# Values of the sparse heads in three rounded terms, their remainders on VectorE, and transposes one product sooner at two seams

**Profiler page.** How to read it: one execution, slowest core, us unless ns; L and a number is a source line. 1 busy time by engine, 2 the same in 40 slices (tenths; PEclk the granted TensorE clock), 3 DMA queues, 4 the chain that set the end, 5 groups by cost and what they waited for, 6 DMA issues and landing times.

```text
span 2216.5 us, 26341 instructions
## 1 busy us (share of the span) xinstructions
PE 2207.5 (100%) x10092; PEld 1833.4 (83%) x10092; DVE 1594.2 (72%) x2208; ACT 1158.5 (52%) x1615; POOL 18.7 (1%) x20
## 2 busy tenths in 40 slices
PE   9999999999999999999999999999999999999998
PEld 7888888888888888888888888888888888888887
DVE  7777675788878888544566778757887888884444
ACT  7556674654454544443574546556545454544443
POOL 0000000000000000000030000000000000000000
PEclk9999999999999999999999999999999999999999
DMA  9554555677777777676656753457777677766664
GB/s 337 185 171 158 183 174 188 218 233 223 238 227 228 229 228 236 198 228 199 192 174 180 264 161 105 142 164 238 228 241 233 222 228 232 237 218 201 193 194 153
DMA packets 128429, 459.00 MB, mean 207 GB/s; under 512 B 14800, under 2 KB 17104, under 8 KB 127536
## 3 DMA queue, kind: packets, MB, share of 16 engines
q1 hardware_dynamic: 127888, 456.65, 65.1%
q0 software_dynamic: 128, 0.49, 0.1%
q10 hardware_dynamic: 288, 0.18, 0.0%
HBM read 443.72 MB, written 2.10 MB: 201 GB/s over the span
## 4 chain that ended last, share of the span: by engine, by line
PE 99%; DMA 0%; DVE 0%; SPq 0%; ACT 0%; issue 0%; DVEq 0%; ACTq 0%
PE bank L623 98%; PE bank L789 0%; PE bank L803 0%; DMA raw<-in_mem 0%; PE bank L830 0%; PE bank L932 0%; DVE x L1483 0%; PE bank L779 0%; PE bank L925 0%; PE bank L926 0%; PE bank L927 0%; PE bank L930 0%; PE bank L929 0%; DVE lo L1330 0%; ACT hi L1020 0%; ACT h L1074 0%
## 5 line engine op out<-in xcount | busy, mean ns | idle before, releaser
L1330 DVE TENSOR_TENSOR lo<-raw,hi 128x1024 fp32r<-128x1024 f32 x774 | 943.8, 1224 | 501.6 <-ACT hi L1020 495.4
L623 PE MATMUL bank<-hi,h 128*128 128x512 f32 x3904 | 1226.7, 392 | 0.5 <-ACT h L1074 0.5
L1020 ACT ACTIVATE hi<-raw 128x1024 fp32r<-128x1024 f32 x774 | 815.0, 1059 | 775.7 <-PE bank L623 749.1
L623 PEld LDWEIGHTS bank<-hi,h 128*128 128x128 f32 x3904 | 732.6, 188 | 152.9 <-ACT h L1074 1.0
L623 PE MATMUL bank<-lo,h 128*128 128x512 f32 x1952 | 759.9, 389 | 0.0
L623 PE MATMUL bank<-hi,mid 128*128 128x512 f32 x1408 | 433.6, 389 | 0.0
L623 PEld LDWEIGHTS bank<-lo,h 128*128 128x128 f32 x1952 | 366.7, 188 | 73.9
L623 PEld LDWEIGHTS bank<-hi,mid 128*128 128x128 f32 x1408 | 264.3, 188 | 54.7
L623 PE MATMUL bank<-lo,mid 128*128 128x512 f32 x704 | 273.9, 389 | 0.0
L623 PE MATMUL bank<-hi,o 128*128 128x512 f32 x512 | 164.4, 394 | 0.0
L1581 DVE STREAM_TRANSPOSE cv<-mf 32x256 f32<-32x256 f32 x352 | 153.4, 436 | 6.5
(11 more groups left out here) (253 smaller groups left out, 1186.2 us busy)
## 6 DMA issues: line engine op xcount, KB each, us to landing
raw<-in_gate SPq DMA_DIRECT2D x176, 512.0 KB, 3.8
raw<-in_up SPq DMA_DIRECT2D x176, 512.0 KB, 3.6
raw<-in_down SPq DMA_DIRECT2D x176, 512.0 KB, 4.1
raw<-in_in SPq DMA_DIRECT2D x136, 512.0 KB, 4.0
raw<-in_out SPq DMA_DIRECT2D x64, 512.0 KB, 3.6
taps<-in_taps SPq DMA_DIRECT2D x44, 512.0 KB, 5.1
raw<-in_mem SPq DMA_DIRECT2D x30, 512.0 KB, 4.2
st<-st SPq DMA_DIRECT2D x22, 448.0 KB
```

The lines of the kernel that those rows point to most:

```text
L623: return mm(out, lhsT, rhs, start=first, stop=last, skip_group_check=True)
L1020: act(hi[k][:, 0:w], raw[k][:, 0:w], ACT.Copy).then_inc(hi_done, 1)
L1330: tt(lo[k][:, 0:w], raw[k][:, 0:w], hi[k][:, 0:w].bitcast(F32), ALU.subtract).then_inc(lo_done, 1)
```

**Timings so far.**

| | before |
|---|---|
| median of 3 runs | 2218.72 us (2218.61 to 2218.84) |
| the profiled execution | 2218.26 us, span 2216.5 us |
| TensorE (PE) busy | 2207.5 us (100%), 10,092 matmuls |
| VectorE (DVE) busy | 1594.2 us (72%) |
| ScalarE (ACT) busy | 1158.5 us (52%) |
| chain that ended last | PE 99% |
| stretch of heads 1340 to 1380 us | PE 40.00, DVE 33.17, ACT 24.83 of 40 us, PEclk 1.00 |

**Reference program.**

```python
o_cmp = jnp.einsum('bghtc,bcgd->btghd', p_c, v_cmp)      # compressed blocks
o_s   = jnp.einsum('bghtm,bgtmd->btghd', p_s, vg)        # selected blocks (values vs)
o_w   = jnp.einsum('bghts,bsgd->bthd', p_w, vwin)        # window (values vw)
o = gates[..., 0:1] * o_cmp + gates[..., 1:2] * o_sel + gates[..., 2:3] * o_win
attn = jnp.concatenate([o_mix, o_mem], axis=-1) @ w_o[i]
x = x + rmsnorm(attn, norm_g[i, 1])
h = rmsnorm(x, norm_g[i, 2])                             # the seam to the FFN
f = conv_ffn(h, w_gate, w_up, conv_w, conv_b, w_down)
```

**Patch.** The 256-column products of a head's probabilities with the first 128 tokens' values were f32 products; each becomes three rounded products (rounded by rounded, the values' remainder by rounded, rounded by the probabilities' remainder). VectorE splits the values once (`v0split`), and forms the probabilities' remainders (`rests`) inside the next head's `nsaA`, between the two sets of maxima, where the small subtraction on `pct` goes too. ScalarE's copy of bank 7 becomes two copies. In `first_feed` the last product of the second piece goes behind the transposes.

```diff
+    do(at("qb", 1), "v0split", on="dve")
...
-                        rest(0, i, n + i)
+                        rest(0, i, n + i, (0, 1) if i == 0 else (0,))
                     turn_first(f, 1)
+                    rest(0, 1, n + 1, (1,))
...
             def nsaB(hd):
                 pe_.wait_ge(np_ready, hd + 1)
-                take(6, npt_dve, hd + 1)
+                take(6, npt_dve, 2 * hd + 1)
...
-                take(7, npt_act, 3 * hd + 3)
+                take(7, npt_dve, 2 * hd + 2)
...
-                pe_.wait_ge(npt_act, 3 * hd + 3)
-                pe_.wait_ge(npt_dve, hd + 1)
+                pe_.wait_ge(npt_act, 4 * hd + 4)
+                pe_.wait_ge(npt_dve, 2 * hd + 2)
                 if hd == 0:
+                    pe_.wait_ge(v0_done, 1)
...
-                add(O[:, 0:T], v1[:, 0, vs], pts[:, 0:T], True, False)
+                for i, (v, pt) in enumerate(((vs, pts), (vw, ptw))):
+                    add(O[:, 0:T], v0h[:, v], pt[:], i == 0, False)
+                    add(O[:, 0:T], v0l[:, v], pt[:], False, False)
+                    add(O[:, 0:T], v0h[:, v], ptl[:, i, :], False, False)
                 for t in range(2):
                     add(O[:, half(t)], vcmp[t][:, g, :], pct[:, :], False, False)
-                add(O[:, 0:T], v1[:, 0, vw], ptw[:, 0:T], False, False)
-                add(O[:, P:T], v1[:, 1, vs], ptw[:, T:T + P], False, False)
-                add(O[:, P:T], v1[:, 1, vw], ptw[:, T + P:2 * T], False).then_inc(pv_ready, 1)
+                add(O[:, P:T], v1[:, 1, vs], ptx[:, 0:P], False, False)
+                add(O[:, P:T], v1[:, 1, vw], ptx[:, P:T], False).then_inc(pv_ready, 1)
...
-                act(ptw[:], B[7][:, :], ACT.Copy).then_inc(npt_act, 1)
+                act(ptw[:], B[7][:, 0:T], ACT.Copy).then_inc(npt_act, 1)
+                act(ptx[:], B[7][:, T:2 * T], ACT.Copy).then_inc(npt_act, 1)
...
                 ts(nb[:, 5:8], mxs[:, 5:8], GUARD, -SCALE, ALU.max, ALU.mult).then_inc(nb0_ready, 1)
+                if hd:
+                    rests(hd - 1)
                 dve.wait_ge(ns_ready, 2 * hd + 2)
...
+            def v0split():
+                dve.wait_ge(kept, 2 * where_v + 2)
+                finish(copy(v0h[:], v1[:, 0, :]))
+                tt(v0l[:], v1[:, 0, :], v0h[:].bitcast(F32), ALU.subtract).then_inc(v0_done, 1)
+
+            def rests(hd):
+                dve.wait_ge(npt_act, 4 * hd + 2)
+                low = pct[0:P // 2, :]
+                tt(low, B[6][0:P // 2, T:T + P], low.bitcast(F32), ALU.subtract)
+                tt(ptl[:, 0, :], B[6][:, 0:T], pts[:].bitcast(F32), ALU.subtract).then_inc(npt_dve, 1)
+                dve.wait_ge(npt_act, 4 * hd + 4)
+                tt(ptl[:, 1, :], B[7][:, 0:T], ptw[:].bitcast(F32), ALU.subtract).then_inc(npt_dve, 1)
+
             def nsaB(hd):
-                dve.wait_ge(npt_act, 3 * hd + 2)
-                low = pct[0:P // 2, :]
-                tt(low, B[6][0:P // 2, T:T + P], low.bitcast(F32), ALU.subtract).then_inc(npt_dve, 1)
+                if hd == HEADS - 1:
+                    rests(hd)
```

More of the change, by code:

```diff
@@ L316, in schedule @@
     stage("qc", at("qc") + 4, "q2", rope=4)
-    base = at("qa", 4)
+    do(at("qb", 1), "v0split", on="dve")
     for g in range(MEM_HEADS):
@@ L375, in build @@
             ("vh", [P, T], F32R), ("ve", [P, T], F32)])
+        _, v0h = region([("vcmp_front", [P, GROUPS, P], F32R), ("v0h", [P, W], F32R)])
         mem_d, = region([("mem_d", [P, 4, T], F32)])
@@ L405, in build @@
         shadow = [("o_b", [P, DT, 2, T], F32R), ("memT_b", [P, DT, T], F32)] + [(n + "_b", s, d) for n, s, d in common]
-        (v1, cosf, sinf, ropeD, w2, pe, ps0, ps1, psc, pts, ptw, G, vcmp1, pct, pcr) = region(
+        (v1, cosf, sinf, ropeD, w2, pe, ps0, ps1, psc, pts, ptw, ptx, G, vcmp1, pct, pcr) = region(
             shadow + [("v1", [P, 2, W], F32), ("cosf", [P, 2, P], F32), ("sinf", [P, 2, P], F32),
@@ L409, in build @@
                       ("pe", [P, 2, CMP_LEN], F32), ("ps0", [P, 2, P], F32), ("ps1", [P, 2, T], F32),
-                      ("psc", [P, P], F32), ("pts", [P, T], F32), ("ptw", [P, W], F32),
+                      ("psc", [P, P], F32), ("pts", [P, T], F32R), ("ptw", [P, T], F32R), ("ptx", [P, T], F32),
                       ("G", [P, HEADS, 6], F32), ("vcmp1", [P, GROUPS, P], F32R), ("pct", [P, P], F32R),
                       ("pcr", [P, 2, NC + 1], F32)])[len(shadow):]
+        ptl, = region(shadow + [("v1_d", [P, 2, W], F32), ("cosf_d", [P, 2, P], F32), ("sinf_d", [P, 2, P], F32),
+                                ("ropeD_d", [P, 2, 2, W], F32), ("ptl", [P, 2, T], F32R)])[len(shadow) + 4:]
+        v0l, = region(shadow + [("v0l", [P, W], F32R)])[len(shadow):]
         row2, = region(shadow + [("v1_c", [P, 2, W], F32), ("row2", [P, D], F32)])[len(shadow) + 1:]
@@ L452, in build @@
         hid_evac, hidT_done, hexp_done, hs_done = sem("hid_evac"), sem("hidT_done"), sem("hexp_done"), sem("hs_done")
-        cmpm_done, cmp_done, pad_done = sem("cmpm_done"), sem("cmp_done"), sem("pad_done")
+        cmpm_done, cmp_done, pad_done, v0_done = sem("cmpm_done"), sem("cmp_done"), sem("pad_done"), sem("v0_done")
         ang_done, sin_done, cos_done, trig_done = sem("ang_done"), sem("sin_done"), sem("cos_done"), sem("trig_done")
@@ L531, in feed_of @@
             return 1 + (c.last >= PLAN.at("g0.0")) + (c.last >= PLAN.at("kcvc")) + (c.last >= PLAN.at("g1.0"))
+        where_v = [v[0] for v in PLAN.direct].index("vsvw")
         block = ctx.enter_context(nc.Block())
@@ L714, in rounded, with rest @@
                         add(B[c.banks[t]][:, :], u, lo[k][:, q * W:(q + 1) * W], False, False)
-                def rest(t, p, n):
+                def rest(t, p, n, qs=(0, 1)):
                     k = n % RING
-                    for q in range(2):
+                    for q in qs:
                         m = add(B[c.banks[t]][:, :], h[:, 2 * p + q, 1, half(t)], hi[k][:, q * W:(q + 1) * W], False,
@@ L1700, in _ @@
                     "stickC": stickC, "conv": conv, "rxturn": rxturn, "turnmid": turnmid, "gateup": gateup, "midlo": midlo, "gatesT": gatesT,
-                    "windows": windows, "hidT": hidT, "cmp": cmp, "pad": pad, "nsaA": nsaA, "nsaS": nsaS, "nsaB": nsaB, "nsaC": nsaC}
+                    "windows": windows, "hidT": hidT, "cmp": cmp, "pad": pad, "v0split": v0split, "nsaA": nsaA, "nsaS": nsaS, "nsaB": nsaB, "nsaC": nsaC}
             for n in range(-LEAD, TICKS):
```

**Outcome.** Run time stayed within half a per cent, up by 0.19%.

| | before | after |
|---|---|---|
| median | 2218.76 us (2218.24 to 2220.1, 16 runs) | 2223.06 us (2222.64 to 2223.89, 16 runs) |
| ratio to before | | 1.0019, 95% interval 1.0012 to 1.0025 |
| the profiled execution's span | 2216.5 us | 2221.3 us |
| from the first to the last head's transposes | 1326.5 to 1433.1, 106.6 us | 1326.9 to 1438.2, 111.3 us |

What follows compares the result with a forecast made beforehand. TensorE was taken to bound the whole span, so only what shortens or stalls its stream counts. The terms -0.4 - 1.2 + 2.5 were stated as about +0.8 us, giving 2219.4 us, range 2216.0 to 2223.0.

Steps and rivals of the forecast that it cites:

- The wait that would appear: In tight heads TensorE would wait for ScalarE's fourth exponential, held back by the delayed second bias, about 0.65 us.
- The price of a subtraction: Two added 256-column subtractions per head on VectorE, between the two maxima, would take 0.42 us each.
- TensorE's saving: Per head, two f32 value products become three rounded ones each: nothing to 0.13 us saved, taken as 0.1; 1.2 in all.
- The seams: At two seams the transposes start one product, about 0.23 us, earlier, shortening a 0.5 us wait: at most 0.4 us saved.
- The stall: TensorE waiting on the delayed exponential in three to four tight heads and seven loose ones: about 2.5 us added.
- The total: Sum over seams and heads, -0.4 - 1.2 + 2.5, stated as about +0.8 us; predicted time 2219.4 us.
- VectorE's one split of the values: Before the heads, VectorE splits the values once; claimed to cost little, with no size given.
- same: The outcome that the kernel's time would be neither faster nor slower; chance 0.74, against 0.13 each for faster and slower.

**Why the kernel became slower, and where the prediction was right and wrong.**

The main cause is the place of VectorE's remainders in the chain from head to head. Between the two sets of maxima they hold back the second bias by 0.86 us; ScalarE's fourth exponential waits for that bias, TensorE for that exponential (it frees bank 4 for the products with the values), and the end of the exponentials, the scaling and the head's output come late after it. With the same instructions put behind the second bias the kernel took 2218.21 us instead of 2223.06; with the remainders alone, and the old f32 products, it took 2223.79. So neither VectorE's amount of work nor the rounded products made it slower.

- **The wait that would appear: right.** The prediction counted only what shortens or stalls TensorE's stream and named the wait for the fourth exponential as the stall. It came: 2.7 us in four early heads, the longest 0.7 (0.65 had been forecast for one head). The Trainium skill, page "PSUM — Partial Sum Buffer", section "PSUM bank collisions raise a hardware error", asks for semaphores by bank and quadrant, or more simply by bank, not by address; this kernel guards bank 4 as a whole. No run here tests what two engines in one bank do, and a guard by address would have held these products too: the exponential reads columns 0 to 127 of the bank, and the first products write columns 0 to 255.
- **The price of a subtraction: right.** The rows before had 0.42 us for a 128x256 subtraction out of a bank; the new ones took 0.40 and 0.41, and the next instruction began 0.33 us after the start of each, so that the three together cost 0.86. The Trainium skill, page "VectorE: DVE Perf Modes", section "The TRN2 errata — SBUF-src ops pay a fixed extra latency per instruction", gives (N+151)/0.96 ns for an f32 addition of two tensors, by an estimate 424 ns for N = 256; the trace's subtractions out of a bank agree, a little below.
- **TensorE's saving: right.** Forecast was 0.1 us a head and 1.2 us in all, from 0.43 us for a f32 product of 256 columns and 0.12 to 0.15 for a rounded one. A rounded one takes 0.12 us of the stream (starts 1414.75, 1414.87, 1414.99). The six records from 1429.40 to 1430.25 before hold a f32 product and four small ones that took 0.42 us after (1415.51 to 1415.93), which leaves 0.43. Without remainders a late head went from 9.51 to 9.38 us, 1.6 us over twelve heads.
- **The seams: right in kind, small.** The products' wait of 0.5 us for the feed went to 0.0; up to 0.4 us had been hoped for. From the transposes to the next ones the first seam took 3.25 us before (392.98 to 396.23) and 3.31 after (393.38 to 396.69) with one product of 0.23 us more inside, so 0.17 us were gained there; the second took 3.25 and 3.32, a gain of 0.16. No run timed the seams alone.
- **The stall: wrong in size.** The sum had 2.5 us for it. Measured, the remainders cost 2223.06 - 2217.49 = 5.6 us, more than twice that (2217.49 us is the kernel that forms no remainders). The step that failed read slack from single heads: how late one exponential is for one product. What sets the time is the length of the whole loop from one head's maxima to the next head's, against TensorE's work in it. Early heads, where VectorE also rotates the queries, have almost no slack in that loop: four of them went from TensorE's 9.51 us to 10.60, 1.09 us instead of 0.65. Late heads went from 9.51 to 9.74, where 9.38 was to be had: 0.36 us for the stall, where the forecast had 0 to 0.15. It looked at the exponential alone and missed the second exit of the loop, the output that leaves bank 4 late (eight waits of TensorE, 1.3 us, four of them in late heads). That the loop sets these lengths, and not the products, is shown by the kernel with the remainders and the old products: its heads took 10.62 and 9.74 us too.
- **The total.** Four early heads lost 4.4 us, three late ones 0.7; two heads that hold eight more transposes gave back 0.2 each (10.53 us before, 10.29 after), and the first and the last lost 0.1 together. So the heads' stretch grew by 4.7 us, the seams gave 0.3 back: 4.4, and 4.3 was measured. VectorE's one split of the values ahead of the heads moved nothing: the changed kernel was 0.43 us behind the kernel before both at 410.6 and at 1322.8 us. The forecast's terms, -0.4, -1.2 and +2.5, add up to +0.9, not to the +0.8 that it states or the +0.7 that its time holds; with 5.6 for the stall they give 4.0, so this one term accounts for nearly all of the miss. That "same" had the highest chance and came true says little for the sum: 4.3 us are 0.2% of the time.
- **What stays even in the better place.** Behind the second bias two early heads still take 10.06 us, on VectorE, and TensorE waited twice for a remainder, 0.5 us in all; so VectorE's work eats TensorE's saving there, and the time came out no different from before (0.9997, interval 0.9987 to 1.0006).

**What to carry to other kernels.**

When work is added to an engine that isn't the bottleneck, follow the loop: from its place through every engine back to the same place one round later, and compare that length with the bottleneck's work per round. An insertion of 0.86 us between two steps that another engine waits for cost 5.6 us over the twelve heads; the same insertion behind the last step that is waited for cost about 0.7 by the medians (2218.21 against 2217.49), which isn't clear of noise. Slack read off one instruction of one round said too much here, since a bank can hold the loop at more than one place: here at the products and again at the output.

**What the runs showed of the hardware.**

A f32 product of 256 columns by 128 rows appears as two matmul records and took 0.43 us; two such products in three rounded terms each, six records of 256 columns at 0.12 us apart, are shorter by 0.13 us a head. The weight loads of the rounded products are listed with 0.19 us each (186 to 192 ns) and yet didn't hold the products to that pace. The first product behind a wait cost more: from its start to the next product's 0.22 us where TensorE had stood idle 0.66 (1353.30 to 1353.52), 0.17 where only its weight load had waited, 0.21 us (1414.58 to 1414.75), and 0.12 without remainders (1409.95 to 1410.06). So a stall cost TensorE more than the idle time listed: the waits of its products in the stretch of the heads add up to 4.0 us, and the stretch is 5.5 us longer than without remainders (111.3 against 105.8).
